# Moving the left tile of layer 1's key projection from the router's steps of layer 0 into the expert loop

## The chip, the cores and the metric

The program runs on one core of a Trainium2 chip, in float32. The metric is the device time of one execution in microseconds (us), from three runs of the kernel, and one further execution was recorded by the hardware profiler. TensorE multiplies, VectorE (DVE), ScalarE (ACT) and GpSimd (POOL) compute on vectors, and SyncE (SP) issues nearly all loads of weights.

## The reference, cut to what matters

A decoder trunk of two layers (`DEPTH = 2`) works on 512 tokens of width 1024. Each layer is a mixer, an attention into 256 memory tokens and a mixture of experts, each followed by a layer norm.

```
for l in range(DEPTH):
    mix = even_mixer(x, ...) if l % 2 == 0 else odd_mixer(x, ...)
    x = layer_norm(ALPHA * x + mix, ...)
    xa = memory_cross_attn(x, mem, wq_x[l], wk_x[l], wv_x[l], wo_x[l])
    x = layer_norm(ALPHA * x + xa, ...)
    ff = hierarchical_moe(x, wr_group[l], br_group[l], wr_expert[l], br_expert[l], w1[l], w3[l], w2[l])
    x = layer_norm(ALPHA * x + ff, ...)

def memory_cross_attn(x, mem, wq, wk, wv, wo):
    q = (x @ wq).reshape(B, S, N_XHEADS, XHEAD_DIM)
    k = (mem @ wk).reshape(B, M, N_XHEADS, XHEAD_DIM)
    v = (mem @ wv).reshape(B, M, N_XHEADS, XHEAD_DIM)
    ...

def expert_block(args):            # for each of 32 experts of a layer
    hid = jax.nn.silu(xblk @ w1[e]) * (xblk @ w3[e])
    return hid @ w2[e]
```

The keys and values of layer 1 depend on `mem` and on weights alone, and not on x. So their products may be made at any time before layer 1's attention.

## The kernel before

**Weights** come in tiles of 2 MB. They lie in six slots of SBUF (`ring`, 0 to 5) and in two further areas that serve as slots 6 (`area_x`) and 7 (`area_kv`) when nothing else is in them. `schedule()` writes one list, `stream`, of all tiles in the order in which SP issues their loads, and `place_tiles()` gives each tile its slot and the event that must have happened before the load may start (the last matmul group that reads the tile lying there before). SP walks through this list in order, and a load that waits for its slot holds back all loads behind it. A tile of the experts is one contiguous matrix (`load_moe`). A tile of a projection is one half of the columns of a 1024 x 1024 matrix, so 2 KB from each row (line 690).

**The expert loop** (`experts`) takes the 32 experts of a layer in 16 pairs, each with six tiles: two times w1 and w3, and two times w2. For a pair p TensorE does this: the first hidden product (`hidden`, line 1111, or line 1101 in the pairs 0 and 15, whose tiles are loaded and released in halves), half of the previous pair's rows back to the tokens (lines 1164 and 1165), the second hidden product, small transposes (lines 1080 and 1122) with the rest of the previous pair's rows, and the output product (line 1151, or line 1138 in pairs 0 and 15). A slot comes free when the hidden or output product that reads it has ended. The rows of x for a pair are gathered from DRAM by POOL (line 2012).

**Tiles of layer 1's keys and values** are taken early. `LOOP_TILES` puts the right key tile into pair 3 of layer 0's loop and the left value tile into pair 8, in two pieces each, one before and one after the first hidden product (`loop_piece`; a piece of the keys is 32 matmuls of line 875, one of the values 16 of line 893). The last value tile is "kept" in slot 2 and multiplied after the loop, between the transposes of x. The left key tile, ("k", 1, 0), is loaded into slot 1 before the experts' tiles and multiplied in four quarters (`key_quarter`, line 883) between the router's steps of layer 0: after `route(l, 2)`, after `route(l, 3)`, and two after `slot_table`.

**The router's steps** link the attention to the loop. DVE ends the layer norm of the last 128 rows (line 1561), TensorE transposes them (line 819) and multiplies with the router's weights (line 1023), DVE chooses the experts, TensorE ranks (lines 1032 to 1041), DVE compares (lines 1762 to 1767), TensorE sums the table (line 1048), DVE writes `from_row` (line 1773), and POOL gathers the first pair's rows.

**PSUM banks** are given out in rotation by `job` outside of the loop and fixed within it (`job_at`). Bank BX takes the turned rows X and the extra pieces.

**After layer 0's loop** SP loads the first tiles of layer 1's mixer, ("cg", 1, 0) and ("z", 1, 0), in line 690; ACT splits the first into two parts (line 1282) before it turns to the transposed x (line 1256).

## Time and profile before

| | us |
|---|---|
| median of 3 runs | 1684.74 (1680.61 to 1685.47) |
| the profiled execution | 1686.83 |
| its span from the first to the last instruction | 1685.0 |
| TensorE busy in it | 1579.2 (94%) |
| DVE busy | 702.5 (42%) |
| ACT busy | 340.0 (20%) |
| moved by DMA | 490.47 MB, 291 GB/s over the span |

TensorE's busy share is not its load: its instructions are pipelined, their ends are modelled, and they also count as busy when the granted clock is at its lower level. What counts in each stretch is what TensorE waits for. The page cuts the span into 40 slices of 42.1 us. Layer 0's expert loop fills the slices 9 to 20 (counted from 1), layer 1's the slices 29 to 40.

### The profile page before, as it was taken

The numbers are of one execution on the slowest core, as the hardware profiler recorded it, in microseconds if no ns is written. First come the engines' busy times: TensorE is split into PE (matmuls) and PEld (weight loads), VectorE is DVE, ScalarE is ACT, GpSimd is POOL, SyncE is SP. The second block draws the span as 40 slices with busy tenths as digits, with TensorE's granted clock in tenths as the row PEclk, the third lists the DMA queues.
The fourth block names the chain that finished last, engine by engine and source line by source line (L and its number), as shares of the span: only waits on it lengthen the run. The fifth ranks groups of instructions, "written<-read, shape, count | busy, mean of one in ns | idle before, by whom it ended". The sixth has DMA issues, their size and how long they took to land.

```text
span 1685.0 us, 18208 instructions
## 1 busy us (share of the span) xinstructions
PE 1579.2 (94%) x7496; PEld 939.4 (56%) x7496; DVE 702.5 (42%) x1151; ACT 340.0 (20%) x532; POOL 88.9 (5%) x119
## 2 busy tenths in 40 slices
PE   8999999999999999899999999999799998989994
PEld 6879877844534344344478878868344343433441
DVE  4756344633233223233555366346333332323336
ACT  4233441111111111111231212421111111111110
POOL 3000000100100000000000000001000000000000
PEclk9999999899999999999999999998799999999997
DMA  9225411699999999999742222035799999999992
GB/s 309 86 90 180 146 50 75 254 389 420 367 426 427 421 426 425 427 428 424 306 161 93 88 84 90 36 156 220 312 401 427 426 426 428 426 427 426 426 421 89
DMA packets 71219, 490.47 MB, mean 291 GB/s; under 512 B 7376, under 2 KB 7456, under 8 KB 43488
## 3 DMA queue, kind: packets, MB, share of 16 engines
q1 hardware_dynamic: 62704, 468.73, 68.0%
q0 software_dynamic: 8432, 20.55, 3.4%
q8 instruction: 63, 1.03, 0.3%
q14 instruction: 20, 0.16, 0.0%
HBM read 491.35 MB, written 6.29 MB: 295 GB/s over the span
## 4 chain that ended last, share of the span: by engine, by line
PE 73%; DMA 21%; DVE 3%; issue 1%; ACT 1%; SPq 1%; DVEq 0%; POOLq 0%
PE ps L748 28%; DMA ring<-in_w_dram 16%; PE ps L1111 15%; PE ps L1151 6%; DMA area_x<-in_w_dram 5%; PE ps L1101 3%; PE ps L1164 2%; PE ps L1138 2%; PE ps L1165 2%; PE ps L956 2%; PE ps L991 2%; PE ps L819 1%; PE ps L1080 1%; PE ps L777 1%; PE ps L1023 1%
## 5 line engine op out<-in xcount | busy, mean ns | idle before, releaser
L1111 PE MATMUL ps<-ring,area_b 128*64 128x512 f32 x1424 | 401.0, 600 | 29.6 <-DMA ring<-in_w_dram 21.6
L1111 PEld LDWEIGHTS ps<-ring,area_b 128*64 128x64 f32 x1424 | 131.0, 138 | 226.7 <-issue 226.7
L1856 DVE TENSOR_TENSOR area_a<-area_a,ps 64x512 f32<-64x512 f32 x64 | 69.3, 1082 | 412.8 <-ACT area_a L1400 412.6
L1151 PE MATMUL ps<-ring,area_a 128*64 128x512 f32 x736 | 198.4, 595 | 0.0
L1876 DVE TENSOR_TENSOR xs<-xs,ps 128x512 f32<-128x512 f32 x240 | 151.2, 683 | 26.2 <-PE ps L1165 24.5
L1534 DVE TENSOR_TENSOR w_lo<-ring,w_hi 128x2048 fp32r<-128x2048 f32 x50 | 112.2, 2289 | 101.7 <-ACT w_hi L1282 101.7
L1400 ACT ACTIVATE area_a<-ps 64x512 f32<-64x512 f32 x64 | 37.8, 591 | 512.9 <-PE ps L1111 458.9
L1863 DVE SCALAR_TENSOR_TENSOR y_lo<-ps,gate_of,y_hi 128x512 fp32r<-128x512 f32 x64 | 48.1, 751 | 203.4 <-ACT y_hi L1409 203.4
L1111 PE MATMUL ps<-area_x,area_b 128*64 128x512 f32 x272 | 123.4, 608 | 4.0 <-DMA ring<-in_w_dram 4.0
L1151 PEld LDWEIGHTS ps<-ring,area_a 128*64 128x64 f32 x736 | 60.8, 137 | 95.9 <-issue 95.9
L1164 PE MATMUL ps<-y_hi,selector 128*128 128x512 f32 x256 | 110.7, 432 | 2.3 <-DVE xs L1876 2.2
L1282 ACT ACTIVATE w_hi<-ring 128x2048 fp32r<-128x2048 f32 x50 | 93.1, 1914 | 85.3 <-PE ps L748 79.2
L1165 PE MATMUL ps<-y_lo,selector 128*128 128x512 f32 x256 | 100.8, 394 | 0.0
L1409 ACT ACTIVATE y_hi<-ps,gate_of 128x512 fp32r<-128x512 f32 x64 | 44.0, 687 | 224.2 <-PE ps L1151 195.5
L748 PE MATMUL ps<-x_hi,w_hi 128*128 128x512 f32 x320 | 79.2, 390 | 1.2 <-issue 1.2
L748 PE MATMUL ps<-x_lo,w_hi 128*128 128x512 f32 x320 | 79.0, 389 | 0.0
L748 PE MATMUL ps<-x_hi,w_lo 128*128 128x512 f32 x320 | 79.0, 389 | 0.0
L2012 POOL DMA_INDIRECT area_b<-x_rows,from_row x32 | 32.1, 1004 | 762.6 <-PE ps L1080 715.3
L1164 PEld LDWEIGHTS ps<-y_hi,selector 128*128 128x128 f32 x256 | 48.1, 188 | 38.1 <-issue 28.5
L748 PEld LDWEIGHTS ps<-x_hi,w_hi 128*128 128x128 f32 x320 | 59.9, 188 | 13.7 <-issue 1.4
L748 PEld LDWEIGHTS ps<-x_lo,w_hi 128*128 128x128 f32 x320 | 60.1, 188 | 12.4
L748 PEld LDWEIGHTS ps<-x_hi,w_lo 128*128 128x128 f32 x320 | 60.1, 188 | 12.4
(238 smaller groups left out, 1961.8 us busy)
## 6 DMA issues: line engine op xcount, KB each, us to landing
ring<-in_w_dram SPq DMA_DIRECT2D x135, 2048.0 KB, 23.0
area_x<-in_w_dram SPq DMA_DIRECT2D x23, 2048.0 KB, 22.3
ring<-in_w_dram SPq DMA_DIRECT2D x38, 1024.0 KB, 17.9
area_kv<-in_w_dram SPq DMA_DIRECT2D x10, 2048.0 KB, 26.0
ring<-in_w_in_odd_dram SPq DMA_DIRECT2D x6, 2048.0 KB, 9.1
ring<-in_wk_x_dram SPq DMA_DIRECT2D x4, 2048.0 KB, 8.1
ring<-in_wv_x_dram SPq DMA_DIRECT2D x4, 2048.0 KB, 11.2
ring<-in_wq_x_dram SPq DMA_DIRECT2D x4, 2048.0 KB, 7.8
```

The costliest lines, as they stand in the source:

```text
L748: mm = pe.matmul(dst, stationary, moving, start=(n == 0 and i == 0), stop=(n == 2 and k == KD - 1))
L1101: mm = pe.matmul(dst[half * SLOTS:(half + 1) * SLOTS, :], xgt[:, k, b * SLOTS:(b + 1) * SLOTS], w[:, half * 2048 + k % 4 * HID:half * 2048 ...
L1111: mm = pe.matmul(dst[half * SLOTS:(half + 1) * SLOTS, :], xgt[:, k, b * SLOTS:(b + 1) * SLOTS], w[half][:, k * HID:(k + 1) * HID], start=( ...
L1151: mm = pe.matmul(dst[b * SLOTS:(b + 1) * SLOTS, :], hidt[b][:, q, :], w[b][:, q * D + h * HALF:q * D + (h + 1) * HALF], start=(q == 0), st ...
L1164: pe.matmul(dst, stationary, y_hi[:, h, :], start=True, stop=False)
L1165: pe.matmul(dst, stationary, y_lo[:, h, :], start=False, stop=True).then_inc(*at_.fills("C", p, n))
L1282: act.activation(w_hi[number % 2][:, ks, :], tile_view(slot, KD)[:, ks, :], ACT.Copy).then_inc(w_hi_set, 1)
L1409: act.activation(y_hi[:, h, :], ps[:, Y_BANKS[h], :], ACT.Copy, scale=gate_column(at_, p)).then_inc(at_.y_hi_set, 1)
L1534: dve.tensor_tensor(w_lo[number % 2][:, ks, :], tile_view(slot, KD)[:, ks, :], w_hi[number % 2][:, ks, :].bitcast(F32), ALU.subtract).then ...
L1856: dve.tensor_tensor(hid[b].rearrange("s (q p) -> s p q", q=4), silu_sb.rearrange("s (p q) -> s p q", q=4), ps[SLOTS:P, H_BANKS[b], :].rear ...
L1863: dve.scalar_tensor_tensor(out=y_lo[:, h, :], in0=ps[:, Y_BANKS[h], :], scalar=gate_column(at_, p), in1=y_hi[:, h, :].bitcast(F32), op0=AL ...
L1876: add = dve.tensor_tensor(acc, acc, ps[:, CHUNK_BANKS[n], :], ALU.add)
```

## The change

The left key tile of layer 1 leaves the router's steps: its entry in the stream, its four quarters on TensorE and their four drains on ACT are gone, and `key_quarter` with them. It becomes a third extra tile of layer 0's loop, in pair 11, made in two pieces like the right one. The left value tile goes from pair 8 to pair 7. The rotation of slots in layer 0 becomes 0, 1, 4, 5, 2, 3, 6: slot 1, until now last in it, is second, since the key tile no longer lies there.

```
-SLOT_ORDER = ((0, 4, 5, 2, 3, AREA_X, 1), (1, 0, AREA_KV, 4, 5, 2, 3, AREA_X))
+SLOT_ORDER = ((0, 1, 4, 5, 2, 3, AREA_X), (1, 0, AREA_KV, 4, 5, 2, 3, AREA_X))
...
-LOOP_TILES = {3: "k", 8: "v"}
-LOOP_TILE = {"k": 1, "v": 0}
+LOOP_TILES = {3: ("k", 1), 7: ("v", 0), 11: ("k", 0)}
...
         area_free(AREA_X, "route", l, TT - 1)
-        quarter = lambda n: job("k", 1, 0, n) if l == 0 else None
-        if l == 0:
-            tile("whole", "k", 1, 0, "k", 1, 0, 3)
         xt_jobs(3 * l + 2, [2])
         job("route", l, 2)
-        quarter(0)
         xt_jobs(3 * l + 2, [3])
         job("route", l, 3)
-        quarter(1)
         job("rank", l)
         job("table", l)
-        quarter(2)
-        quarter(3)
...
-            def loop_piece(what, n):
-                (key_piece if what == "k" else value_piece)(1, LOOP_TILE[what], n)
+            def loop_piece(extra, n):
+                what, c = extra
+                (key_piece if what == "k" else value_piece)(1, c, n)
...
                 transpose_x(3 * l + 2, [2])
                 route(l, 2)
-                quarter(0)
                 transpose_x(3 * l + 2, [3])
                 route(l, 3)
-                quarter(1)
                 rank(l)
                 slot_table(l)
-                quarter(2)
-                quarter(3)
                 experts(l)
```

TensorE at the router's steps of layer 0, before the change (line 883 is a quarter of the key tile, line 1080 the first pair's rows, line 1101 its hidden products):

```order
L819 MATMUL ps<-ident,xs 128x128 x8
L1023 MATMUL ps<-wr,area_x 128x36 x8
L883 MATMUL ps<-area_e,ring 128x256 x8
L1032 MATMUL ps<-work,before 128x96
L1033 MATMUL ps<-work,ones 128x64
L1034 MATMUL ps<-work,ones 128x32
L1038 MATMUL ps<-work,ones 128x32 x6
L1040 MATMUL ps<-work,before 128x32
L1041 MATMUL ps<-work,ones 128x32
L1048 MATMUL ps<-area_a 64x16 x16
L883 MATMUL ps<-area_e,ring 128x256 x16
L1080 MATMUL ps<-ident,area_b 128x128 x8
```

The same place after the change, where all lines of TensorE's part have lower numbers (1009 for 1023, 1034 for 1048, 1066 for 1080):

```order
L811 MATMUL ps<-ident,xs 128x128 x8
L1009 MATMUL ps<-wr,area_x 128x36 x8
L1018 MATMUL ps<-work,before 128x96
L1019 MATMUL ps<-work,ones 128x64
L1020 MATMUL ps<-work,ones 128x32
L1024 MATMUL ps<-work,ones 128x32 x6
L1026 MATMUL ps<-work,before 128x32
L1027 MATMUL ps<-work,ones 128x32
L1034 MATMUL ps<-area_a 64x16 x16
L1066 MATMUL ps<-ident,area_b 128x128 x8
```

Nothing stands between the router's steps on TensorE any more, nor between the table and the first pair's rows.

SP's loads for the pairs 10 and 11 of layer 0, before the change (w1, w3 and w2 are experts' tiles, and the waits name the bank whose matmuls free the slot):

```order
L659 DMA ring<-in_w3_dram 128x4096 [waits bank_filled3]
L659 DMA ring<-in_w2_dram 128x4096 [waits bank_filled3]
L659 DMA ring<-in_w2_dram 128x4096 [waits bank_filled5]
L659 DMA area_x<-in_w1_dram 128x4096 [waits bank_filled5]
L659 DMA ring<-in_w3_dram 128x4096 [waits bank_filled2]
L659 DMA ring<-in_w1_dram 128x4096 [waits bank_filled2]
```

The same place after the change:

```order
L651 DMA ring<-in_w3_dram 128x4096 [waits bank_filled3]
L651 DMA ring<-in_w2_dram 128x4096 [waits bank_filled3]
L651 DMA ring<-in_w2_dram 128x4096 [waits bank_filled5]
L682 DMA ring<-in_wk_x_dram 128x8x512 [waits bank_filled5]
L651 DMA area_x<-in_w1_dram 128x4096 [waits bank_filled2]
L651 DMA ring<-in_w3_dram 128x4096 [waits bank_filled2]
L651 DMA ring<-in_w1_dram 128x4096 [waits bank_filled3]
```

A load of keys now stands ahead of pair 11's six tiles. The extra pieces on TensorE stand ahead of and behind that pair's first hidden product, as they do in pair 3.

At the end of layer 0's loop two releases change places, which the names don't tell. Before, ("cg", 1, 0) goes into slot 0, which the output product of pair 14 frees, and ("z", 1, 0) into slot 1, freed by that of pair 15. Now ("cg", 1, 0) must wait for pair 15's output product, and ("z", 1, 0), behind it in the list, waits with it. The rotation of banks outside of the loops is shifted by four from layer 0's loop on; the kept value tile's two pieces go to the banks 5 and 6, which two of the last rows back to the tokens also use, no longer to 1 and 2.

## Rows read from the trace of the kernel before

**Rows 1.** The page: DMA's busy share in tenths, 40 slices of the span.

```profile
DMA  9225411699999999999742222035799999999992
```

**Rows 2.** The chain that ended last: start, length, what; both loops' first products, pairs 9, 10.

```profile
346.37 13.88 PE ps L1101 x64
...
621.67 6.87 PE ps L1111 x32
...
648.57 6.89 PE ps L1111 x32
...
1195.00 15.86 PE ps L1101 x64
```

**Rows 3.** TensorE in order of time: first hidden products of pairs 6, 7, 8; second of 14.

```profile
522.19 7.09 PE L1111 MATMUL ps<-ring,area_b 128*64 128x512 f32 x32 [0.71 <-DMA ring<-in_w_dram]
...
552.25 7.09 PE L1111 MATMUL ps<-ring,area_b 128*64 128x512 f32 x32 [2.19 <-DMA ring<-in_w_dram]
...
587.70 7.09 PE L1111 MATMUL ps<-ring,area_b 128*64 128x512 f32 x32 [0.53 <-DMA ring<-in_w_dram]
...
779.09 0.61 PE L1111 MATMUL ps<-ring,area_b 128*64 128x512 f32 x1 [0.67 <-DMA area_x<-in_w_dram]
```

**Rows 4.** SP in order of time: the load of pair 4's first tile.

```profile
447.87 0.33 SPq L659 DMA_DIRECT2D ring<-in_w_dram  x1
```

**Rows 5.** Windows: each engine's busy us, then granted clock (1.00 is full), DMA share, GB/s.

```profile
446.00:448.00 2.00, 2.00 (x11) 1.75 (x10) 0.00 (x0) 0.12 (x1) 0.00 (x0) 1.00 0.37 156
```

**Rows 6.** TensorE in order of time: a piece of the right key tile, pair 3.

```profile
426.54 7.17 PE L875 MATMUL ps<-area_e,ring 128*128 128x256 f32 x32
```

**Rows 7.** TensorE, router's steps of layer 0: quarters, and the first pair's rows (line 1080).

```profile
319.73 3.70 PE L883 MATMUL ps<-area_e,ring 128*128 128x256 f32 x16
...
336.00 8.54 PE L883 MATMUL ps<-area_e,ring 128*128 128x256 f32 x32
344.38 0.60 PE L1080 MATMUL ps<-ident,area_b 128*128 128x128 f32 x4
```

**Rows 8.** TensorE, layer 1: the first pair's rows after its router's steps.

```profile
1192.08 1.12 PE L1080 MATMUL ps<-ident,area_b 128*128 128x128 f32 x4 [7.74 <-DMA area_b<-x_rows,from_row]
```

**Rows 9.** DVE, router's steps of layer 0.

```profile
320.20 1.28 DVE L1561 SCALAR_TENSOR_TENSOR xs<-xs,rstd,gb 128x1024 f32<-128x1024 f32 x1
...
327.07 0.20 DVE L1737 TENSOR_TENSOR area_e<-ps,br 128x36 f32<-128x36 f32 x1 [0.45 <-PE ps L1023]
...
333.05 0.42 DVE L1762 TENSOR_TENSOR work<-work,ps 128x256 f32<-128x256 f32 x1 [1.78 <-PE ps L1041]
...
336.12 0.17 DVE L1773 TENSOR_SCALAR from_row<-ps 128x16 int32<-128x16 f32 x1 [0.39 <-PE ps L1048]
```

**Rows 10.** DVE, router's steps of layer 1.

```profile
1168.30 1.28 DVE L1561 SCALAR_TENSOR_TENSOR xs<-xs,rstd,gb 128x1024 f32<-128x1024 f32 x1
...
1180.79 0.42 DVE L1762 TENSOR_TENSOR work<-work,ps 128x256 f32<-128x256 f32 x1 [0.61 <-PE ps L1041]
...
1184.39 0.17 DVE L1773 TENSOR_SCALAR from_row<-ps 128x16 int32<-128x16 f32 x1 [0.93 <-PE ps L1048]
```

**Rows 11.** Windows in layer 1's router, columns as in rows 5: the clock falls.

```profile
1165.00:1169.00 4.00, 2.22 (x19) 1.89 (x17) 3.79 (x8) 0.96 (x2) 0.98 (x1) 0.90 1.01 428
1169.00:1173.00 4.00, 2.62 (x12) 2.26 (x12) 3.51 (x15) 1.20 (x2) 2.21 (x4) 0.50 1.01 418
```

**Rows 12.** ACT in order of time, after layer 0's loop.

```profile
829.36 3.71 ACT L1282 ACTIVATE w_hi<-ring 128x2048 fp32r<-128x2048 f32 x2 [5.15 <-DMA ring<-in_w_in_odd_dram]
...
837.51 1.08 ACT L1256 ACTIVATE x_hi<-ps 128x512 fp32r<-128x512 f32 x2 [0.57 <-PE ps L819]
844.82 0.60 ACT L1253 ACTIVATE area_kv<-ps 128x512 f32<-128x512 f32 x1 [6.22 <-PE ps L893]
```

**Rows 13.** The load of ("z", 1, 0) by its line: issue time, and time to landing.

```profile
L690 SPq DMA_DIRECT2D ring<-in_w_in_odd_dram x1: 368/368/368, 823.5 to 823.5; - x1
...
DMA to landing us min/median/max: 12.1/12.1/12.1
```

More of the change, by code:

```diff
@@ L126, in moe_tiles @@
         if l == 0 and p in LOOP_TILES:
-            what = LOOP_TILES[p]
-            stream.append(("turn", (what, 1, LOOP_TILE[what]), (what, 1, LOOP_TILE[what], 1)))
+            what, c = LOOP_TILES[p]
+            stream.append(("turn", (what, 1, c), (what, 1, c, 1)))
         for j in js:
@@ L144, in moe_jobs @@
             if extra:
-                job_at(BX, extra, 1, LOOP_TILE[extra], 0)
+                job_at(BX, extra[0], 1, extra[1], 0)
             job_at(BHA, "H", l, p, 0)
             if extra:
-                job_at(BX, extra, 1, LOOP_TILE[extra], 1)
+                job_at(BX, extra[0], 1, extra[1], 1)
             if p == 0:
@@ L877, in key_piece @@
                 mm.then_inc(done, 1)
-            def key_quarter(l, c, n):
-                w = weights("k", l, c)
-                dst, done = begin("k", l, c, n)
-                for k in range(KD):
-                    mm = pe.matmul(dst[:, 0:MEM], w[:, k, n * P:(n + 1) * P], memt[:, k, :], start=(k == 0), stop=(k == KD - 1))
-                mm.then_inc(done, 1)
-            def loop_piece(what, n):
-                (key_piece if what == "k" else value_piece)(1, LOOP_TILE[what], n)
+            def loop_piece(extra, n):
+                what, c = extra
+                (key_piece if what == "k" else value_piece)(1, c, n)
             def value_piece(l, c, m):
@@ L976, in attention @@
                 for c in range(2):
-                    for j in range(4 if (l, c) == (1, 0) else 2):
+                    for j in range(2):
                         wait_drained(pe, "k", l, c, j)
@@ L1230, in _ @@
                 attention(l)
-                quarter = lambda n: key_quarter(1, 0, n) if l == 0 else None
                 transpose_x(3 * l + 2, [2])
                 route(l, 2)
-                quarter(0)
                 transpose_x(3 * l + 2, [3])
                 route(l, 3)
-                quarter(1)
                 rank(l)
                 slot_table(l)
-                quarter(2)
-                quarter(3)
                 experts(l)
@@ L1286, in key_piece, with loop_piece @@
                 drain(("k", l, c, j), kt[:, n:n + 2, :], bank("k", l, c, j).rearrange("p (q m) -> p q m", q=2))
-            def key_quarter(l, c, n):
-                drain(("k", l, c, n), kt[:, 4 * c + n, :], bank("k", l, c, n)[:, 0:MEM])
-            def loop_piece(what, n):
-                (key_piece if what == "k" else value_piece)(1, LOOP_TILE[what], n)
+            def loop_piece(extra, n):
+                what, c = extra
+                (key_piece if what == "k" else value_piece)(1, c, n)
             def value_piece(l, c, m):
@@ L1464, in _ @@
                 attention(l)
-                quarter = lambda n: key_quarter(1, 0, n) if l == 0 else None
                 copy_xt(3 * l + 2, range(3))
-                quarter(0)
                 copy_xt(3 * l + 2, [3])
-                quarter(1)
                 act.wait_ge(gate_in_ready, l + 1)
```

2 lines of the change are left out of this document (removed).

## The prediction

> **What bounds the kernel now.** I read the page first, for the load on DMA: it is busy through the whole of layer 0's expert loop, nine tenths or more in slices 9 to 19 [rows 1]. So in this stretch the time may be set by the loads and not by TensorE. The chain of waits gives TensorE's own pace: pair 10 starts 26.90 us after pair 9 (648.57 - 621.67) where nothing is waited for [rows 2]. The order of time on TensorE gives the other pace. The first hidden product of the pairs 6, 7 and 8 starts when a load has landed, at 522.19, 552.25 and 587.70 us [rows 3]. From 6 to 7 that is 30.06 us for six tiles and one gather, 3.2 us more than TensorE needs. So from pair 6 on the loads bind, and they still do in pair 14, whose second product waits until 779.09 us [rows 3]. From there TensorE runs to the loop's end without a long wait.
>
> Before that TensorE binds. The queue of loads last ran dry just ahead of pair 4: SP could issue that pair's first tile only at 447.87 us, after the second piece of the right key tile [rows 4], and DMA's share fell to 0.37 [rows 5]. Everything that the loads did earlier is forgotten at this point. The end of the loop is this point plus the number of tiles behind it times the price of one.
>
> **Part 1, the extra tile in the loop.** Before, one tile of projections (the left values) stands behind the point at which the queue ran dry, and now there are two. The tile in pair 7 or 8 makes no difference to the end, since both places are behind that point. The price is in rows 3: from pair 7 to pair 8 seven tiles took 587.70 - 552.25 = 35.45 us, where six took 30.06, so a projection's tile costs 5.39 us. The bounds: 5.0 us is an expert's tile with its share of the gather (30.06 / 6), and 0 if the loads had room after all. I take 5.4, since it was measured on a tile of the same form in the same stretch. Nor does the freed slot 1 give this back: it lets pair 1's first tile come early, ahead of the dry point, where TensorE binds.
>
> By the Trainium skill (DMA: Bandwidth & Descriptors, section Specifications) transfers run at line rate from 512 bytes on, and by this the 2 KB rows of the key tile would cost no more than an expert's tile, 5.0 us. The trace disagrees, with 5.39 us in rows 3.
>
> TensorE gets two pieces of 7.1 us more (the second start after 426.54 us is 7.1 us later, the busy time 7.17) [rows 6], so pair 11 costs it 26.9 + 14.2 = 41.1 us. Call T the landing of pair 11's second tile. The first piece runs while pair 11's first two tiles are still in flight, so it lies beside them: the key tile lands some 9.8 us ahead of T, and the piece needs 7.1. From T on TensorE needs the pair's 26.9 and the second piece, 34.0 in all, so it starts pair 12 at T + 34.0, where the load lands at T + 30.1. It is 3.9 us late, then 0.8 late in pair 13, and on time in pair 14 (T + 87.8 against T + 90.2). The slot for pair 12's first tile is released late, 14.1 us after T by the second piece. By then, at five us a tile, two of the four tiles ahead of it have landed, so the queue doesn't run dry. The cover for both pieces is thus the 3.2 us per pair that TensorE waits anyway. **This part: +5.4 us.**
>
> **Part 2, the router's steps.** What goes is 3.7 + 3.7 + 8.5 us of TensorE and four short drains on ACT. Most of it lies beside other work. The last two quarters end at 344.5 us, and the first pair's rows follow at 344.38 [rows 7], while DVE had given out `from_row` at 336.12 [rows 9]: 8.26 us. Layer 1 has the same steps without quarters, so it is the pattern. There the rows follow 7.69 us behind `from_row` (1192.08 - 1184.39) [rows 8, 10], and what ends the wait is the gather from DRAM. So the quarters hid under the gather, and only 0.57 us of them stood on the path. In DVE's steps the quarters cost two waits: 0.45 us ahead of line 1737 and 1.78 us ahead of line 1762 [rows 9], where layer 1 waits 0.61 at line 1762 [rows 10]. Yet from line 1561 to `from_row` layer 0 takes 336.12 - 320.20 = 15.92 us and layer 1 takes 16.09 [rows 9, 10]. What takes the gain back is the clock. In layer 1 the granted clock falls in the window from 1165 us and stands at 0.50 (1.2 GHz) from 1169 us on, where TensorE only had the router's small products with gaps between them [rows 11]. The quarters are the work that keeps it up in layer 0.
>
> The lower clock goes on into the loop. From the rows' first transpose to the first hidden product it is 1.99 us in layer 0 (346.37 - 344.38) and 2.92 in layer 1, and the hidden products of pair 0 take 13.88 against 15.86 us [rows 2, 7, 8]. The sum for layer 0 without quarters, by the pattern of layer 1: +0.17 - 0.57 + 0.93 + 1.98 = +2.5 us. It is not covered, since TensorE binds in the pairs 0 to 4, and it shifts the dry point. The bounds: with the clock up everywhere the quarters' waits go and nothing is lost, -0.45 - 1.17 - 0.57 = -2.2 us; with the clock low for two or three us longer than in layer 1, some +3.8. I take +2.5, as layer 1 is the same code with the same idle times. **This part: +2.5 us.**
>
> The Trainium skill (TensorE: Matmul & The Clock Gate, section Why this matters for your kernels) warns of pauses between bursts of matmuls as what lowers the clock, which speaks against this change too. But by it the short gaps in the router's steps would do no harm, and only the long wait for the gather would; that is the second rival below.
>
> **Part 3, behind the loop.** ("cg", 1, 0) was issued before pair 15's output product, and ACT began to split it when it landed, at 829.36 us [rows 12]. Now it is issued with ("z", 1, 0), which was issued at 823.5 us and landed 12.1 us later behind another tile [rows 13]. Alone it should take 12.1 less a tile's 5.4 and at least some 8 in all, so it lands at about 831.5, and at worst at 835.6. ACT's split of 3.71 us then ends between 835.2 and 839.3, and the first transposed x needs ACT at 837.51: at worst 1.8 us late. Behind it ACT idles for 6.22 us [rows 12], which takes this up before the last rows of x come. What is queued behind ACT's wait is the drain of a value piece and that x, and nobody else. The kept piece's new bank waits for a DVE addition that is over when TensorE gets there. I put both at nothing; the bound is 2 us. The left key tile's two drains in the loop (ACT is idle for most of it) cost nothing. In layer 1 all is as before, only later.
>
> **Sum:** 5.4 + 2.5 + 0 = +7.9 us. The profiled execution, 1686.83 us with a span of 1685.0, would become 1694.7. It is 2.1 us above the median of the runs, so against the median the forecast is 1684.74 + 7.9 = **1692.6 us**, with a range of its own of 1690.5 to 1694.
>
> **Rivals.** *The load is covered after all.* If the queue has room in the loop, only part 2 is left: 1684.7 + 2.5 = 1687.2. For it: TensorE's share is 9 tenths too. Against: the waits of rows 3 are all for loads. Chance 0.11.
>
> *The clock falls only at the gather.* DVE's steps then gain 0.45 + 1.17 = 1.6 us where I counted a loss of 0.17, and the rest stays: part 2 is +0.7, the time 1690.8. Rows 11 speak against it. Chance 0.12. *The clock stays up throughout*: part 2 is -2.2, the time 1684.7 + 5.4 - 2.2 = 1687.9. Against it stands the same wait of over 7 us for the gather. Chance 0.07.
>
> *TensorE becomes the bound in the loop.* If it can't make up for the pieces in the pairs 12 to 14, the end moves by up to 14.2 in place of 5.4, which gives 1701.4. It decides from the point where TensorE enters pair 15 late. Chance 0.05. *("cg", 1, 0) comes later than the bound of part 3* and holds up ACT beyond its idle time: 2 to 4 us more, 1694.6 to 1696.6. Chance 0.04.
>
> *The quarters stood on the router's path (faster).* If all 15.9 us of them did, the loop would start that much earlier, and the change would give -15.9 + 5.4 = -10.5, so 1674.2. It wins as soon as more than 5.4 us of them were on the path. For it: DVE waits behind them twice. Against: these waits add up to 2.2 us, and layer 1 shows the gather where the last two stood. Chance 0.03. That the change does nothing at all, 1684.7, would take a free slot 1 that pays for both parts; it falls under the first rival.
>
> **How the numbers follow.** The forecast has 0.58. A difference of 0.3%, about 5.1 us, is what a measurement can tell from none; the line is at 1689.8. Above it lie the forecast, the late TensorE, the late load, and two thirds of the rival at 1690.8, which is near the line: 0.58 + 0.05 + 0.04 + 0.08 = 0.75. Within it: 0.11 + 0.07 + 0.04 = 0.22. Faster: 0.03. The range from 1686.5 to 1697 takes in all but TensorE as the bound, the fast rival and some spread of the runs.
>
> **What would show it.** In the trace of the changed kernel the first pair's rows should follow `from_row` by about 7.7 us with the gather as releaser, the hidden products of pair 0 should take near 15.9 us, and the windows of the router's steps should show a clock of 0.50. The dry point should come near 450.4 us, and the first product of pair 14 should start some 7.9 us later than before, after a wait for a load. After the loop ACT should wait for ("cg", 1, 0) until some 2 us later than the shift alone. I am wrong if pair 0's hidden products stay at 13.9 us, if pair 14 doesn't wait for a load, or if the shift at the end of layer 0's loop and at the end of the span differ by over 2 us.

## The result, and the profile after

| | before | after |
|---|---|---|
| median of 11 runs each, us | 1684.74 (1680.61 to 1688.69) | 1691.08 (1686.95 to 1692.29) |
| ratio | | 1.0037, 95% interval 1.0028 to 1.0047 |
| the profiled execution, us | 1686.83 | 1692.17 |
| its span, us | 1685.0 | 1690.3 |

The changed kernel is 6.3 us slower. That is clear of the spread of the runs (the interval of the ratio gives 4.7 to 7.9 us). The forecast was 1692.6 with slower as the likeliest case. Of all timed runs one, of e4 below, was far above the rest (1829.2 us) and is left out of that kernel's median. In the changed kernel all of TensorE's lines have lower numbers (1097 for 1111, 1087 for 1101, 1124 for 1138, 867 for 875), and so have DVE's (1535 for 1561, 1747 for 1773).

**The router's steps.** DVE in order of time, the lines of [rows 9]:

```profile
315.85 1.28 DVE L1535 SCALAR_TENSOR_TENSOR xs<-xs,rstd,gb 128x1024 f32<-128x1024 f32 x1
...
323.52 0.20 DVE L1711 TENSOR_TENSOR area_e<-ps,br 128x36 f32<-128x36 f32 x1 [1.25 <-PE ps L1009]
...
328.33 0.42 DVE L1736 TENSOR_TENSOR work<-work,ps 128x256 f32<-128x256 f32 x1 [0.61 <-PE ps L1027]
...
331.93 0.17 DVE L1747 TENSOR_SCALAR from_row<-ps 128x16 int32<-128x16 f32 x1 [0.92 <-PE ps L1034]
```

From line 1535 to `from_row` it is 331.93 - 315.85 = 16.08 us, as the pattern of layer 1 had it (16.09). The wait ahead of the comparison fell from 1.78 to 0.61, and the one ahead of line 1711 rose from 0.45 to 1.25: the quarter is gone from TensorE, and the router's own products run at half the clock. TensorE in order of time and then its chain of waits (start, length, what), which answer to [rows 7] and [rows 2]:

```profile
317.19 1.97 PE L811 MATMUL ps<-ident,xs 128*128 128x128 f32 x8 [1.64 <-DVE xs L1535]
...
329.98 1.90 PE L1034 MATMUL ps<-area_a 128*64 128x16 f32 x32 [1.76 <-DVE area_a L1741]
339.35 1.12 PE L1066 MATMUL ps<-ident,area_b 128*128 128x128 f32 x4 [7.47 <-DMA area_b<-x_rows,from_row]
...
342.28 15.94 PE ps L1087 x64
...
363.63 8.67 PE ps L1124 x32
372.31 6.87 PE ps L1097 x32
```

The first two rows show the longest gaps between the router's products. The first pair's rows follow `from_row` by 7.42 us, with the gather as releaser; the hidden products of pair 0 take 15.94 us. The windows (busy us of PE, PEld, DVE, ACT and POOL, then granted clock, DMA share, GB/s) show why:

```profile
312.00:316.00 4.00, 2.76 (x24) 2.44 (x22) 3.79 (x8) 1.08 (x2) 0.98 (x1) 0.96 1.01 426
316.00:320.00 4.00, 2.08 (x9) 1.71 (x9) 3.58 (x13) 1.20 (x2) 2.21 (x4) 0.50 1.02 418
...
328.00:332.00 4.00, 2.12 (x34) 1.87 (x33) 2.52 (x5) 0.00 (x0) 0.00 (x0) 0.50 1.05 439
336.00:340.00 4.00, 0.65 (x3) 0.65 (x4) 3.66 (x13) 0.00 (x0) 0.00 (x0) 0.50 0.52 206
340.00:344.00 4.00, 3.31 (x13) 1.35 (x13) 3.25 (x12) 2.27 (x3) 0.93 (x1) 0.50 0.02 4
344.00:348.00 4.00, 4.00 (x16) 1.24 (x14) 0.00 (x0) 0.21 (x1) 0.06 (x1) 0.70 0.30 84
348.00:352.00 4.00, 4.00 (x20) 1.26 (x18) 0.00 (x0) 0.59 (x1) 0.00 (x0) 1.00 0.79 254
446.00:448.00 2.00, 2.00 (x11) 1.70 (x10) 0.04 (x1) 0.60 (x1) 0.00 (x0) 1.00 0.16 66
```

The clock stands at 0.50 (1.2 GHz) from the router's steps until the hidden products have run for some time. Line 1124, the output product of pair 0, takes 8.67 us. In the kernel before the chain of waits had these rows for it, in layer 0 and in layer 1:

```profile
365.67 7.09 PE ps L1138 x32
...
1216.29 8.63 PE ps L1138 x32
```

Its 1.6 us more were not in the forecast. Whether the missing quarters are their cause is taken up under part 2 below.

**The dry point.** SP in order of time, the load of pair 4's first tile, which answers to [rows 4]; the last window above answers to [rows 5]:

```profile
447.38 0.80 SPq L651 DMA_DIRECT2D ring<-in_w_dram  x2
```

It comes 0.5 us earlier than before, not 2.5 later. The cause is ahead of the change: line 1535 starts at 315.85 us, and before it was 320.20. Of this, e7 below tells more.

**The expert loop.** TensorE in order of time, pair 14's two hidden products, answering to the last row of [rows 3]:

```profile
774.01 7.09 PE L1097 MATMUL ps<-ring,area_b 128*64 128x512 f32 x32 [1.52 <-DMA ring<-in_w_dram]
...
783.80 0.61 PE L1097 MATMUL ps<-ring,area_b 128*64 128x512 f32 x1 [0.66 <-DMA area_x<-in_w_dram]
```

Both wait for loads. The second one comes 783.80 - 447.38 = 336.42 us after the dry point, and before it was 779.09 - 447.87 = 331.22: 5.2 us more for the extra tile.

**Behind the loop.** ACT in order of time, answering to [rows 12]:

```profile
836.46 3.71 ACT L1263 ACTIVATE w_hi<-ring 128x2048 fp32r<-128x2048 f32 x2 [7.54 <-DMA ring<-in_w_in_odd_dram]
...
842.23 1.09 ACT L1237 ACTIVATE x_hi<-ps 128x512 fp32r<-128x512 f32 x2 [0.58 <-PE ps L811]
849.53 0.60 ACT L1234 ACTIVATE area_kv<-ps 128x512 f32<-128x512 f32 x1 [6.22 <-PE ps L879]
```

The split starts 7.1 us later than before, 2.4 more than the loop's shift of 4.7. The transposed x behind it comes 4.7 us later (842.23 against 837.51), with the same 6.22 us of idle time after it: the later load costs nothing. The shift at the end of the loop is 4.7 us, at the end of the span 5.3.

### The profile page after: what moved, and what is told of

Read it like the earlier page. It is cut to its first block, busy times and chain, and to the rows that moved or that the text cites. A ratio compares the mean times of both kernels' runs of the same rounds, so it can differ in the third digit from the quotient of the medians.

```text
span 1690.3 us, 18203 instructions
## 1 busy us (share of the span) xinstructions
PE 1581.8 (94%) x7496; PEld 941.0 (56%) x7496; DVE 702.5 (42%) x1151; ACT 340.1 (20%) x530; POOL 88.8 (5%) x119
## 4 chain that ended last, share of the span: by engine, by line
PE 73%; DMA 20%; DVE 3%; issue 1%; SPq 1%; ACT 1%; DVEq 0%; POOLq 0%
PE ps L740 27%; PE ps L1097 16%; DMA ring<-in_w_dram 14%; PE ps L1137 7%; DMA area_x<-in_w_dram 5%; PE ps L1087 3%; PE ps L1150 2%; PE ps L1124 2%; PE ps L1151 2%; PE ps L942 2%; PE ps L977 2%; PE ps L811 2%; PE ps L1066 2%; PE ps L867 1%; PE ps L769 1%
## 5 line engine op out<-in xcount | busy, mean ns | idle before, releaser
L1097 PE MATMUL ps<-ring,area_b 128*64 128x512 f32 x1408 | 397.6, 595 | 21.0 <-DMA ring<-in_w_dram 14.1
L1097 PE MATMUL ps<-area_x,area_b 128*64 128x512 f32 x288 | 128.8, 600 | 4.4 <-DMA ring<-in_w_dram 4.4
```

What stands on the lines that cost most here:

```text
L1097: mm = pe.matmul(dst[half * SLOTS:(half + 1) * SLOTS, :], xgt[:, k, b * SLOTS:(b + 1) * SLOTS], w[half][:, k * HID:(k + 1) * HID], start=( ...
```

## The experiments

Each kernel was timed together with runs of the kernel before on the same chip; ratios are against those (their medians are 1684.92 us for e1 to e4, 1684.20 for e7 to e10 and 1684.36 for e5, e11 and e12). The numbers that decide most are two stretches of each trace. "Router's stretch" is from the layer norm's last line on DVE to pair 1's first hidden product on TensorE. "Loop's stretch" is from SP's load of pair 4's first tile to the second hidden product of pair 14. Both were read in order of time, as above.

| kernel | median, us | ratio (95% interval) | router's stretch | loop's stretch |
|---|---|---|---|---|
| before | 1684.74 | 1 | 52.4 | 331.22 |
| after | 1691.08 | 1.0037 (1.0028 to 1.0047) | 56.3 | 336.42 |
| e1_no_load | 1686.42 | 1.0005 (0.9994 to 1.0017) | 56.9 | 332.35, no wait for a load |
| e2_no_work | 1696.86 | 1.0064 (1.0044 to 1.0085) | 56.7 | 336.50 |
| e3_after_filler | 1695.45 | 1.0070 (1.0044 to 1.0096) | 56.8 | 336.38 |
| e4_short_quarters | 1693.97 | 1.0051 (1.0031 to 1.0071) | 58.7 | 331.28 |
| e5_pair14 | 1696.78 | 1.0072 (1.0058 to 1.0086) | 56.5 | 342.57, no wait for a load |
| e7_before_again | 1683.51 | 1.0002 (0.9991 to 1.0012) | 54.1 | 331.14 |
| e8_narrow_quarters | 1689.29 | 1.0031 (1.0016 to 1.0047) | 62.6 | 331.22 |
| e9_narrow_work | 1689.81 | 1.0044 (1.0027 to 1.0062) | 56.1 | 336.75 |
| e10_split_work | 1697.01 | 1.0077 (1.0058 to 1.0096) | 56.4 | 336.68 |
| e11_filler_kept_place | 1688.12 | 1.0026 (1.0017 to 1.0035) | 53.9 | 336.75 |
| e12_before_filler_l1 | 1680.54 | 0.9984 (0.9969 to 0.9999) | 55.7 | 330.97 |

### e1_no_load: the extra tile of pair 11 is not loaded

```
             what, c = LOOP_TILES[p]
-            stream.append(("turn", (what, 1, c), (what, 1, c, 1)))
+            if p != 11:
+                stream.append(("turn", (what, 1, c), (what, 1, c, 1)))
...
-                w = weights("k", l, c)
+                if (l, c) == (1, 0):
+                    slot, value, _ = tile_slots["moe", 0, 11, 2 * j]
+                    pe.wait_ge(landed[slot], value)
+                    w = tile_view(slot, KD)
+                else:
+                    w = weights("k", l, c)
```

> The changed kernel without the load of the extra tile in pair 11: its two pieces multiply two of pair 11's own expert tiles, so TensorE does the same work and 2 MB less are moved. The left half of layer 1's keys is therefore not the reference's. Theory (the load is the price): layer 0's loop ends some 5 us earlier than in the changed kernel, so about 1686 us, within 2 us of the kernel before. Rival (TensorE's 14.2 us of pieces are the price): no change, about 1691 us.

It is 4.7 us faster than the changed kernel (5.4 by the ratios). TensorE in order of time, the last two waits for a load in layer 0's loop:

```profile
649.38 0.61 PE L1103 MATMUL ps<-area_x,area_b 128*64 128x512 f32 x1 [3.30 <-DMA ring<-in_w_dram]
...
659.16 7.09 PE L1103 MATMUL ps<-ring,area_b 128*64 128x512 f32 x32 [0.63 <-DMA ring<-in_w_dram]
...
780.91 7.09 PE L1103 MATMUL ps<-ring,area_b 128*64 128x512 f32 x32
```

The first two belong to pair 10. Behind it the two pieces of pair 11, 14.1 us of TensorE, make it the later of the two, and it stays so to the end of the loop. The last line is pair 14's second product. It comes 780.91 - 448.56 = 332.35 us after the dry point, 4.1 us earlier than with the load. So taking the load away gives back 4.1 us of the loop's stretch and not the whole price of the tile, since TensorE's own pace is next, 1.2 us above the kernel before.

### e2_no_work: the tile is loaded, its pieces cut to 4 matmuls in all

```
-                    for k in range(KD):
+                    steps = 1 if (l, c) == (1, 0) else KD
+                    for k in range(steps):
```

> The changed kernel with the load of the extra tile in pair 11, but each of the two pieces cut to 2 of its 16 matmuls, so that TensorE does an eighth of the work. The left half of layer 1's keys is therefore not the reference's. Theory (the load is the price, and the pieces lie under waits for loads): no change, 1690 to 1692 us; the second product of pair 14 starts within 1 us of where it does in the changed kernel. Rival (TensorE's pieces are the price): faster by 5 us or more, 1686 us or less.

The loop is as in the changed kernel: its stretch has 336.50 us, and pair 14's second product comes at 784.94. So the work on TensorE is hidden. But the time is 5.8 us longer than the changed kernel's, with less work. TensorE in order of time, the first piece of the kept value tile, right behind the loop:

```profile
839.72 10.16 PE L880 MATMUL ps<-ring,area_e 128*128 128x512 f32 x16 [4.71 <-issue]
```

TensorE stands for 4.71 us without a wait that the profile shows, and the piece takes 10.16 us. In the changed kernel the piece starts right behind the product ahead of it, at 833.91 us, and takes 7.11. This place is the first instruction behind a branch: when there are more rows than the pairs hold, a further loop runs here (`pe.If(count > 0)`), and with this data it is jumped over. The expectation for the total, 1690 to 1692 us, was missed by this wait.

### e3_after_filler: work on data that is there, where the quarters were

The changed kernel, with four groups of 8 matmuls on `mem` between the router's steps of layer 0, whose products nothing reads.

```
+            def filler(l, n):
+                dst, done = begin("fill", l, n)
+                for k in range(KD):
+                    mm = pe.matmul(dst[:, 0:MEM], memt[:, k, 0:P], memt[:, k, :], start=(k == 0), stop=(k == KD - 1))
+                mm.then_inc(done, 1)
```

> The changed kernel with 64 matmuls (as many as the quarters had) put back between the router's steps of layer 0, on data that lies in SBUF anyway; what they give is thrown away. Nothing else differs. Theory (the quarters kept TensorE's clock up): from the layer norm's last line to the end of pair 0's hidden products it takes 40.0 us as before and not 42.4, pair 0's output product takes 7.1 us and not 8.7, and the time is 2.5 to 4 us less than that of the changed kernel, 1687 to 1688.5. Rival (the quarters only stood in the way, and their going is worth the 2.2 us that they cost DVE and the gather in waits): 2 us slower than the changed kernel, 1693.

TensorE in order of time, the last two fillers and the first pair's rows:

```profile
333.14 9.72 PE L879 MATMUL ps<-area_e 128*128 128x256 f32 x32
342.70 0.60 PE L1077 MATMUL ps<-ident,area_b 128*128 128x128 f32 x4
```

The hidden products of pair 0 took 13.89 us in the chain, so the fillers hold the clock up there. The output product behind them took 9.31 us all the same, where some 7 was expected. And the last two fillers outlasted the gather: the rows came 9.45 us after `from_row`, not 7.42, and so the gain was used up (56.8 us for the router's stretch). And the wait behind the loop is there again, 4.68 us. The total says nothing on the clock.

### e4_short_quarters: before, with one matmul per quarter

```
-                for k in range(KD):
-                    mm = pe.matmul(dst[:, 0:MEM], w[:, k, n * P:(n + 1) * P], memt[:, k, :], start=(k == 0), stop=(k == KD - 1))
+                mm = pe.matmul(dst[:, 0:MEM], w[:, 0, n * P:(n + 1) * P], memt[:, 0, :], start=True, stop=True)
```

> The kernel before, with each quarter of the key tile in the router's steps of layer 0 cut to one of its eight matmuls. Load, slots and loop stay as before. The left half of layer 1's keys is therefore not the reference's. Theory (part 2 of the prediction by itself): the granted clock falls to 0.50 in the router's steps, and the kernel is 2.5 to 4 us slower than before, 1687 to 1689. Rival (quarters on the router's path): up to 2.2 us faster than before, 1682.5.

TensorE in order of time, the first pair's rows and the kept value tile:

```profile
343.88 1.11 PE L1079 MATMUL ps<-ident,area_b 128*128 128x128 f32 x4 [9.47 <-DMA area_b<-x_rows,from_row]
...
835.35 9.81 PE L892 MATMUL ps<-ring,area_e 128*128 128x512 f32 x16 [4.48 <-issue]
```

The wait behind the branch came a third time, now in a version of the kernel before. What e2, e3 and e4 share is another number of TensorE's instructions ahead of that branch: 28 matmuls fewer, 32 more, 28 fewer. The gather took longer than elsewhere (11.44 us from `from_row`), which no other run repeats. For both reasons this kernel decides nothing on part 2. In e8, e9 and e11 the number of matmuls is kept, and in e10 it is changed without a change of the work, to settle the wait.

### e7_before_again: the kernel before, recorded a second time

No edit.

> The kernel before, unchanged, recorded by the profiler once more. In its first recording the granted clock fell to 0.50 between 302 and 308 us, ahead of the router's steps, and the layer norm's last line (1561) started at 320.20 us; in the five recordings of other kernels it fell there in none, and that line started between 315.6 and 316.9 us. Theory (that dip is chance, a matter of the single execution): the line starts at 316 to 317 us here too, so the changed kernel's 4.35 us of head start is no effect of the change. Rival (the dip belongs to the code of the kernel before): 320.2 us again, with the clock at 0.5 to 0.66 in the windows from 300 to 308 us. Either way the median stays at 1684.9 us, within 0.1%.

DVE's layer norm in both recordings, first the kernel before and then e7:

```profile
320.20 1.28 DVE L1561 SCALAR_TENSOR_TENSOR xs<-xs,rstd,gb 128x1024 f32<-128x1024 f32 x1
```

```profile
316.26 1.28 DVE L1561 SCALAR_TENSOR_TENSOR xs<-xs,rstd,gb 128x1024 f32<-128x1024 f32 x1
```

The windows ahead of it, first of the kernel before:

```profile
300.00:304.00 4.00, 4.00 (x23) 3.71 (x23) 3.03 (x9) 0.00 (x0) 0.90 (x2) 0.66 0.17 71
304.00:308.00 4.00, 4.00 (x11) 3.13 (x10) 3.44 (x18) 0.00 (x0) 0.00 (x0) 0.50 0.15 60
```

And of e7:

```profile
300.00:304.00 4.00, 4.00 (x25) 3.54 (x25) 3.52 (x14) 0.00 (x0) 0.56 (x1) 1.00 0.32 131
304.00:308.00 4.00, 4.00 (x19) 3.30 (x19) 3.44 (x18) 0.00 (x0) 0.00 (x0) 1.00 0.10 16
...
316.00:320.00 4.00, 4.00 (x12) 3.21 (x12) 3.62 (x12) 0.00 (x0) 2.15 (x4) 0.57 1.01 416
```

The dip of the clock at 302 to 308 us belongs to one execution, not to the kernel: the theory holds. In e7 another dip, from 316 us, lies within the router's stretch and makes its first quarter 5.39 us long, so that this stretch has 54.1 us and not 52.4. The kernel e12, whose layer 0 is that of the kernel before, has 55.7 us. The loop's stretch is the same within 0.1 us. Against this recording the changed kernel's numbers fall into place: pair 14's second product came at 776.80 here, and 783.80 in the changed kernel, +7.0 us. Of these the router's stretch gives 56.27 - 54.13 = 2.1 and the loop's 336.42 - 331.14 = 5.3; the rest, -0.4, is the earlier start of line 1535.

### e8_narrow_quarters: before, quarters on few columns

```
                 for k in range(KD):
+                    c = MEM if k == 0 else 8
-                    mm = pe.matmul(dst[:, 0:MEM], w[:, k, n * P:(n + 1) * P], memt[:, k, :], start=(k == 0), stop=(k == KD - 1))
+                    mm = pe.matmul(dst[:, 0:c], w[:, k, n * P:(n + 1) * P], memt[:, k, 0:c], start=(k == 0), stop=(k == KD - 1))
```

> The kernel before; of the 8 matmuls of each quarter only the first covers all 256 columns, the other 7 cover 8, so the keys of layer 1 are computed in part. The number of instructions on TensorE stays as it was, which it did not in e4. So this is the second part of the change alone (no work to speak of between the router's steps), with all tiles loaded as before. Prediction's theory: the router's steps and pair 0 get longer by 2.3 to 2.5 us, and the clock stays at 0.50 through them; against the kernel before +2 to +4 us, 1687 to 1689. Rival (the quarters stood on the path, nothing is lost to the clock): -2 us, 1683. For the wait of 4.5 to 4.7 us in issue ahead of the kept value piece, which e2, e3 and e4 showed and which they share with nothing but another number of TensorE instructions ahead of the loop's end: absent here if the place of the branch in the code decides it; there again, with a total of 1694 to 1696, if the lighter work does.

TensorE in order of time, first quarter, route and second quarter:

```profile
315.14 3.99 PE L884 MATMUL ps<-area_e,ring 128*128 128x256 f32 x16
...
321.66 3.60 PE L1024 MATMUL ps<-wr,area_x 128*128 128x36 f32 x16 [0.73 <-issue]
325.07 3.99 PE L884 MATMUL ps<-area_e,ring 128*128 128x256 f32 x16
```

No wait behind the loop: with the old number of instructions it is gone. The rest is another test than was meant. The narrow quarters took at half the clock as long as the full ones at full clock (3.99 us against 3.70 in [rows 7]), so no time was taken away from the path, and the clock stood at 0.50 all the same, as one window shows with TensorE busy in every part of it:

```profile
324.00:328.00 4.00, 4.00 (x18) 3.82 (x19) 2.32 (x12) 0.00 (x0) 0.00 (x0) 0.50 1.01 420
```

DVE's two waits of [rows 9] grew to 3.37 and 4.41 us, and the router's stretch to 62.6. What it does show: 8.5 us more in the router's stretch than in e7 (62.6 - 54.1) moved the dry point from 445.66 to 453.38 us, by 7.7 (its line 1562 came 0.8 earlier), and pair 14's second product by 7.8, from 776.80 to 784.60. A delay in the router's steps passes in full to the end of layer 0's loop. The medians are only 5.1 us apart (1689.29 and 1684.20), so the whole delay is not seen in the total.

### e9_narrow_work: as e2, with all matmuls, on few columns

```
-                    for k in range(KD):
-                        mm = pe.matmul(dst[:, m * MEM:(m + 1) * MEM], w[:, k, n * P:(n + 1) * P], memt[:, k, :],
+                    for k in range(KD):
+                        e = MEM if k == 0 or c == 1 else 8
+                        mm = pe.matmul(dst[:, m * MEM:m * MEM + e], w[:, k, n * P:(n + 1) * P], memt[:, k, 0:e],
```

> The changed kernel; the load of pair 11's extra tile stays, and of the 8 matmuls of each group of its two pieces only the first covers all 256 columns, the other 7 cover 8, so the keys of layer 1 are computed in part. The number of instructions stays (in e2 it fell by 28). Theory (the load costs, the work is hidden): loop and total as in the changed kernel, 1690 to 1692, first product of pair 14 within 1 us of its 774.0 us, no wait in issue ahead of the kept value piece. Rival A (the work on TensorE costs too): 3 us or more faster, 1688 or less. Rival B (it was the lighter work that brought e2's wait in issue of 4.7 us): 1696 again with that wait.

TensorE in order of time, pair 14's second product and the kept piece:

```profile
783.56 0.61 PE L1098 MATMUL ps<-ring,area_b 128*64 128x512 f32 x1 [0.66 <-DMA area_x<-in_w_dram]
...
833.67 7.11 PE L880 MATMUL ps<-ring,area_e 128*128 128x512 f32 x16
```

As the changed kernel, within 0.3 us at both places, and without the wait. The extra load costs; the work on its tile does not. That e2 was slower was the place of the branch.

### e10_split_work: as the changed kernel, 32 instructions more

```
-                    for k in range(KD):
-                        mm = pe.matmul(dst[:, m * MEM:(m + 1) * MEM], w[:, k, n * P:(n + 1) * P], memt[:, k, :],
-                                       start=(k == 0), stop=(k == KD - 1))
+                    e = MEM if c == 1 else MEM // 2
+                    for b in range(0, MEM, e):
+                        for k in range(KD):
+                            mm = pe.matmul(dst[:, m * MEM + b:m * MEM + b + e], w[:, k, n * P:(n + 1) * P],
+                                           memt[:, k, b:b + e], start=(k == 0), stop=(k == KD - 1))
```

> The changed kernel, and the matmuls of the two extra pieces of pair 11 are cut in two halves of 128 columns each: the same products from twice the instructions (32 more on TensorE), in a stretch where it waits for loads. If the place of the branch at the end of layer 0's loop in TensorE's code decides the wait in issue: 4.5 to 4.7 us of it ahead of the kept value piece, a lower clock behind it, and a total of 1695 to 1697 us. If not (the wait belongs to lighter work): no such wait, and 1690.5 to 1692 us.

```profile
840.45 9.37 PE L881 MATMUL ps<-ring,area_e 128*128 128x512 f32 x16 [6.01 <-issue]
```

This is TensorE in order of time at the kept piece. The same products, in a stretch where TensorE waits for loads (the loop's stretch is 336.68 us), and yet a total 5.9 us above the changed kernel, with 6.01 us of idle time behind the branch. So the wait goes with the number of matmuls ahead of the branch and not with the work; only 28 fewer and 32 more were tried, and the mechanism is open. One of the six runs has 1689.85 us, so it may not come in every execution.

### e5_pair14: the third extra tile in pair 14

```
-LOOP_TILES = {3: ("k", 1), 7: ("v", 0), 11: ("k", 0)}
+LOOP_TILES = {3: ("k", 1), 7: ("v", 0), 14: ("k", 0)}
```

> The changed kernel, with the third extra tile in pair 14 in place of pair 11. The queue of loads carries the same tiles, but TensorE has only one pair left in which to make up for the two pieces of 7.1 us each. Prediction's theory (the waits of some 3 us per pair for loads are the cover of the pieces): part of the pieces is no longer covered; the first product of pair 15 and the end of the loop come 5 to 7 us later than in the changed kernel, about 1696 to 1698 us. Rival (the queue of loads alone sets the end of the loop wherever the tile stands): as the changed kernel, 1690 to 1692 us.

TensorE in order of time: pair 13's second product, pair 14's first and second.

```profile
749.32 0.61 PE L1097 MATMUL ps<-ring,area_b 128*64 128x512 f32 x1 [0.69 <-DMA area_x<-in_w_dram]
...
774.40 7.09 PE L1097 MATMUL ps<-ring,area_b 128*64 128x512 f32 x32
...
790.36 0.64 PE L1097 MATMUL ps<-ring,area_b 128*64 128x512 f32 x1
```

From pair 14 on nothing waits for a load, and the kept piece starts at 840.5 us, 6.6 later than in the changed kernel: the pieces cost once TensorE has no pairs left in which to make up for them. This bears out that the waits of 3 us per pair are their cover, as the forecast had it.

### e11_filler_kept_place: e3 and e2 in one, at the old number of instructions

```
+                steps = (8, 8, 7, 5)[n]
+                for k in range(steps):
+                    mm = pe.matmul(dst[:, 0:MEM], memt[:, k, 0:P], memt[:, k, :], start=(k == 0), stop=(k == steps - 1))
...
+                    steps = 1 if (l, c) == (1, 0) else KD
+                    for k in range(steps):
```

> The changed kernel, with fillers between the router's steps of layer 0, where the quarters were (8, 8, 7 and 5 matmuls on mem, whose products nothing reads), and with the two extra pieces of pair 11 cut to 4 matmuls in all, so that the keys of layer 1 are computed in part and the number of TensorE's instructions stays. So the extra tile is in the loop and the router's steps look as they did before. Theory of the clock (what the second part costs is the clock that falls without work in between): hidden products of pair 0 take 13.9 us, from the layer norm's line to pair 1's first product it is 52 to 54 us in place of 56.2, and the total is 2 to 4 us below the changed kernel, 1687 to 1689, so what is left against the kernel before is the extra load. Rival (the clock does not matter for the end, or the fillers cost what they give): 1690.5 to 1692 us. The wait in issue ahead of the kept value piece should be gone, which it was not in e3 with the same fillers and 32 instructions more.

TensorE in order of time: pair 0's hidden products and its output product.

```profile
342.62 13.95 PE L1100 MATMUL ps<-ring,area_b 128*64 128x512 f32 x64
...
361.99 8.69 PE L1137 MATMUL ps<-ring,area_a 128*64 128x512 f32 x32 [0.61 <-ACT area_a L1404]
```

The router's stretch has 53.9 us, as e7's 54.1, and the total is 3.0 us below the changed kernel's (by the ratios, 0.0011 of 1685, 1.9 us). In this recording work between the router's steps gives back 2.4 us of the stretch whatever it computes, with pair 0's hidden products at 13.95 us for 16.01. By the total it is not settled: the intervals of the two ratios overlap, and the difference is 1.9 us, give or take 2.2 (an estimate from the two intervals). The output product took 8.69 us here too, with the work in place. What is left against the kernel before is 3.8 us (4.4 by the ratio), with the router's steps as they were: the load of the extra tile. There is no wait behind the branch.

### e12_before_filler_l1: before, with fillers in layer 1's router

The filler of e11 in the kernel before, between the router's steps of layer 1, where nothing stood.

```
-                quarter = lambda n: key_quarter(1, 0, n) if l == 0 else None
+                quarter = lambda n: key_quarter(1, 0, n) if l == 0 else filler(n)
```

> The kernel before, and in layer 1's router the same sort of filler between the steps as the quarters of layer 0 (8, 8, 7 and 5 matmuls on mem, whose products nothing reads). Theory of the clock: layer 1's router's steps and pair 0 then run as layer 0's do: X to hidden product 1.9 us in place of 2.9, hidden products of pair 0 13.9 in place of 15.9, output product 6.9 in place of 8.5, so from the layer norm's line to pair 1's first product 52 us in place of 56.4, and the total is 3 to 4.5 us below the kernel before, 1680 to 1682. Rival A (fillers stand in the way of the router's own products and cost what they give): 1684 to 1686. Rival B (layer 1's loop waits for loads anyway and takes the gain back): the same, with the gain seen at pair 1 and gone at pair 15.

The chain of waits in layer 1: the last fillers, pair 0's hidden products, its output product.

```profile
1182.56 7.01 PE ps L891 x24
...
1191.41 13.88 PE ps L1109 x64
...
1210.71 7.09 PE ps L1146 x32
```

Layer 1's router's stretch fell from 56.4 to 52.4 us. Of the twelve recordings whose layer 1 has no fillers, ten have 56.4 to 56.9 us, and two (e8, e10) have 54.0 and 54.1, since pair 0's output product was faster there. The median is 3.8 us below that of the kernel before beside it (1684.36), and 2.7 by the ratio, so the kernel is faster, if narrowly by the interval. Rival B, that the loop takes the gain back, falls: from layer 1's layer norm to the end of the span it is 510.1 us, and in the two recordings of the kernel before 516.7 and 515.7.

## Why the prediction was right

**What bounds the kernel** was right. The loop's stretch has 330.97 to 331.28 us in the five recordings with one tile of projections behind the dry point, and 336.38 to 336.75 in the six with two that still wait for loads in pair 14. The earlier part of each trace, whose starts differ by up to 8 us, leaves no mark on this.

**Part 1** was right, in size too. The means of these two groups, 331.17 and 336.58, are 5.4 us apart, where 5.4 was forecast from the pace of the pairs 7 and 8. The work on TensorE is hidden (e9), by the waits of the pairs behind it (e5). In the changed kernel pair 12 and the first product of pair 13 start without a wait for a load, and pair 14 waits again for 1.52 us: the delay is made good by pair 14, as forecast. Any recording of the one group against any of the other gives 5.1 to 5.8 us. By the Trainium skill (DMA: Bandwidth & Descriptors, section Specifications) it would have been 5.0, and the runs still put it above that.

**Part 2** was right in its direction and near in its sum, and part of that is luck. From the layer norm to the end of pair 0's hidden products the changed kernel took 42.4 us and before 40.1, +2.3 for the forecast 2.5. But the clock was taken to be back to full speed behind them, and the output product took 8.67 us, 1.6 more than before. In layer 1 of the kernel before it takes 8.63, so the row was there to be read. With it the pattern of layer 1 gives +4.0, and the router's stretch grew by 3.9 us (52.36 to 56.27).

That pair of recordings overstates it. The recording of the kernel before that the working rests on is the fastest of three with the quarters in place: 52.4, 54.1 (e7) and 55.7 us (e12), mean 54.1. In e7 and e12 the granted clock dipped from 316 to 320 us (0.57 and 0.64) with full quarters in place. The six with nothing in their place and the kernel otherwise as changed (after, e1, e2, e5, e9, e10) have 56.1 to 56.9, mean 56.5. So over all of them it is 2.4 us. Of these 1.4 lie ahead of the output product, where the forecast put all of its 2.5, and 1.1 in it. And the output product is slow with work in place too. These are the chains of waits of e12 and e3, in layer 0:

```profile
362.88 8.79 PE ps L1146 x32
```

```profile
364.53 9.31 PE ps L1135 x32
```

In both the hidden products ahead of it had the full clock (13.9 us), as in e11 with its 8.69. So work between the router's steps does not decide whether the clock dips there, and that this 1.6 us belongs to the change is not shown. The totals don't give part 2 by itself either: e11 leaves 1.9 us, give or take 2.2, and e1, with part 2 and without the load, is 0.8 us above the kernel before by the ratio (-1.0 to 2.9), where its two stretches let one expect some 4.

**The dry point** was missed: 447.38 us, where 450.4 was forecast. The step behind it was that all that stands ahead of the change stays as recorded. It did not: the recording of the kernel before held a dip of the clock at 302 to 308 us that its second recording does not have. That gave the changed kernel's recording 4.35 us ahead of the router's steps, of which the longer stretch took 3.9. So in this pair of recordings the loop alone accounts for the shift of 4.7 us at its end, and reading them without e7 would have put part 2 at nothing.

**Part 3** was right: the later load of ("cg", 1, 0), 2.4 us beyond the shift, fell into ACT's idle time. The difference of the shifts at the end of the loop and of the span, 0.6 us, is within the 2 us set as a bound.

**The sum** was 7.9 and the medians are 6.3 us apart. The recordings against e7 give 7.0 at pair 14. By the ratios it is 5.4 us for the load (after against e1) or 4.4 (e11 against before), which leaves some 1 to 2 for the clock. The load's share in the total is clear of noise, the clock's share in layer 0 is not. What the total has less than the sum is open: the interval of the ratio, 4.7 to 7.9 us, just reaches it, and in code that no kernel here changed, from the kept value piece to layer 1's layer norm, single recordings differ by over 6 us (335.9 in e7, 342.3 in e8).

**The rivals.** That the load is covered falls by e1 and e9, that TensorE becomes the bound by e9 (with e5 showing from which place on it would). That the clock falls only at the gather falls by the windows above: 0.50 already at the router's own products, with gaps of at most 1.8 us between them. The rule of the Trainium skill (TensorE: Matmul & The Clock Gate, section Why this matters for your kernels) by which only the long wait would have lowered it does not describe this stretch. That the quarters stood on the path falls by the result: without them the kernel is slower and the router's stretch longer, and with work back in their place it is 53.9 us (e11).

## What to carry to other kernels

Where a queue of loads sets the pace, find the last point at which it ran dry, and count tiles behind it: one tile more costs its full time there, however idle the engine that uses it is, and the work on it is free while there are waits left to take it up. Work of another kind between small products with gaps, ahead of a long stretch of matmuls, can pay by the clock alone (2.4 us of the router's stretch here in layer 0, as a mean over recordings, and 4.1 in layer 1, where the total fell by 2.7 to 3.8), as long as it ends before the thing that the engine waits for anyway. Before a difference of some 5 us between two recordings is explained, record the unchanged kernel twice.

## What was not expected of the hardware

**A wait behind a branch that depends on the length of the code.** With the number of TensorE's matmuls ahead of the branch as in the kernels before and after (in e11 nearly so), the kept piece starts at once, in all nine recordings. With 28 fewer (e2, e4) or 32 more (e3, e10) TensorE stands for 4.48 to 6.01 us there, and runs at a lower clock behind it, so the piece takes 8.56 to 10.16 us in place of 7.1. e10 has the same work as the changed kernel and is 5.9 us slower. This is as much as the change itself brought, and it would have turned the readings of e2, e3 and e4 had only their totals been looked at.

**A clock that is low while TensorE is busy.** In e8 TensorE is busy for 4.00 of 4.00 us with narrow matmuls and the router's products, and the granted clock is 0.50. Full quarters at the same place hold it at 1.00 in the recording of the kernel before.

**The granted clock dips at other places from one execution to the next.** In two recordings of one kernel it fell at 302 us in one and at 316 us in the other, and the spans were 1685.0 and 1678.5 us.
